# The expert stage of a transformer layer: 46 blocks in another order, the task loop written out, index vectors read in place

**Trace summary.** How to read it: one execution, slowest core, us unless ns; L and a number is a source line. 1 busy time by engine, 2 the same in 40 slices (tenths; PEclk the granted TensorE clock), 3 DMA queues, 4 the chain that set the end, 5 groups by cost and what they waited for, 6 DMA issues and landing times.

```text
span 1490.6 us, 18893 instructions
## 1 busy us (share of the span) xinstructions
PE 1346.0 (90%) x7387; PEld 591.5 (40%) x7387; DVE 288.1 (19%) x539; ACT 203.9 (14%) x348; POOL 131.8 (9%) x247
## 2 busy tenths in 40 slices
PE   2999869757999999999999999999999999999756
PEld 1868748542333333333333333333333333333211
DVE  1633684560000010010001000010000001000026
ACT  3515432200010010000100110000100100001011
POOL 2010030000011011000100100001000000000100
PEclk7799979857999999999999999999999999999966
DMA  9441593459787599999999999999999999999753
GB/s 319 145 144 63 193 354 117 175 218 336 254 293 273 197 328 363 418 356 413 390 417 416 417 418 418 419 417 417 417 418 419 416 416 418 417 418 416 307 195 117
DMA packets 112644, 486.91 MB, mean 327 GB/s; under 512 B 14643, under 2 KB 22842, under 8 KB 79286
## 3 DMA queue, kind: packets, MB, share of 16 engines
q1 hardware_dynamic: 99690, 461.15, 79.1%
q0 software_dynamic: 9824, 21.78, 4.0%
q10 hardware_dynamic: 3076, 3.22, 0.7%
HBM read 473.93 MB, written 19.08 MB: 331 GB/s over the span
## 4 chain that ended last, share of the span: by engine, by line
PE 77%; DMA 9%; DVE 6%; SPq 3%; issue 2%; ACTq 1%; ACT 1%; POOL 0%; DVEq 0%; POOLq 0%
PE psum L1812 40%; PE psum L1826 18%; DMA raw<-in_moe_w_down 5%; PE psum L1499 4%; SPq L424 3%; PE psum L1494 2%; PE psum L1495 2%; PE psum L1496 2%; PE psum L1804 2%; DMA bd_x<-in_lru_wx 1%; PE psum L1648 1%; ACTq L705 1%; DMA raw<-in_w_out 1%; PE psum L1926 1%; DVE acc L1472 1%
## 5 line engine op out<-in xcount | busy, mean ns | idle before, releaser
L1812 PE MATMUL psum<-raw,xa 128*64 128x512 f32 x1536 | 341.4, 597 | 1.0 <-DMA raw<-in_moe_w_up 1.0
L1826 PE MATMUL psum<-raw,aT 128*64 128x512 f32 x1472 | 324.9, 595 | 7.1 <-DMA raw<-in_moe_w_down 6.3
L1812 PE MATMUL psum<-raw,xb 128*64 128x512 f32 x1280 | 284.5, 595 | 0.0
L1416 DVE TENSOR_SCALAR act_t<-psum 128x512 f32<-128x512 f32 x46 | 30.5, 689 | 961.8 <-PE psum L1812 961.8
L1812 PEld LDWEIGHTS psum<-raw,xa 128*64 128x64 f32 x1536 | 106.4, 137 | 208.7 <-issue 204.0
L1826 PEld LDWEIGHTS psum<-raw,aT 128*64 128x64 f32 x1472 | 103.6, 137 | 209.6 <-issue 189.3
L1812 PEld LDWEIGHTS psum<-raw,xb 128*64 128x64 f32 x1280 | 90.2, 137 | 179.4 <-issue 179.4
L929 ACT ACTIVATE glu<-psum 128x512 f32<-128x512 f32 x46 | 25.9, 596 | 309.0 <-PE psum L1812 309.0
L1494 PE MATMUL psum<-hT_hi,w_hi 128*128 128x260 f32 x208 | 59.4, 286 | 0.0
L1495 PE MATMUL psum<-hT_lo,w_hi 128*128 128x260 f32 x208 | 58.8, 283 | 0.0
L1496 PE MATMUL psum<-hT_hi,w_lo 128*128 128x260 f32 x208 | 58.6, 282 | 0.0
(11 more groups left out here) (368 smaller groups left out, 1013.7 us busy)
## 6 DMA issues: line engine op xcount, KB each, us to landing
raw<-in_moe_w_gate SPq DMA_DIRECT2D x128, 1024.0 KB, 19.1
raw<-in_moe_w_up SPq DMA_DIRECT2D x128, 1024.0 KB, 22.1
raw<-in_moe_w_down SPq DMA_DIRECT2D x128, 1024.0 KB, 23.4
raw<-in_ada_w SPq DMA_DIRECT2D x24, 1024.0 KB, 9.1
yrow<-y_scratch SPq DMA_DIRECT2D x4, 2048.0 KB, 9.7
raw<-in_w_in SPq DMA_DIRECT2D x7, 1024.0 KB, 11.6
x<-in_x_prompt SPq DMA_DIRECT2D x2, 2048.0 KB
raw<-in_w_out SPq DMA_DIRECT2D x4, 1024.0 KB, 14.2
```

Of the source, the lines that this page charges most:

```text
L1416: v.tensor_scalar(act_t[:, b, :], bk[bank], 8.0, -6.0, ALU.min, ALU.max).then_inc(u_done, 1)
L1812: last = mm(bk[bank][64 * h:64 * h + 64, :], x[:, 2 * j + kk, at_:at_ + 64], buf(slot)[:, w:w + 512], start=False, stop=(j == 3 and kk == 1))
L1826: last = mm(bk[bank][64 * h:64 * h + 64, :], aT[:, b, k % 4, 64 * (k // 4):64 * (k // 4) + 64], buf(slot)[:, w:w + 512], start=(k == 0), s ...
```

**Timings so far.**

| what | value |
|---|---|
| median of 3 runs | 1494.21 us (1492.57 to 2422.4) |
| profiled execution, own time | 1492.49 us |
| profiled execution, span | 1490.6 us |
| TensorE busy | 1346.0 us, 90% |
| DVE, ACT, POOL busy | 288.1, 203.9 and 131.8 us |
| HBM read | 473.93 MB |
| mean granted TensorE clock | 0.939 |

**Task.**

```python
def moe_ffn(h, router_w, router_b, w_gate, b_gate, w_up, b_up, w_down, b_down):
    ...
    top_v, top_i = lax.top_k(logits, TOP_K)
    top_w = jax.nn.softmax(top_v, axis=-1)
    ...
    xb = x_pad[row_tok].reshape(n_blocks, MOE_BLOCK, D)

    def expert_block(args):
        xblk, e = args
        g = xblk @ w_gate[e] + b_gate[e]
        u = xblk @ w_up[e] + b_up[e]
        g = jnp.minimum(g, SWIGLU_LIMIT)
        u = jnp.clip(u, -SWIGLU_LIMIT, SWIGLU_LIMIT)
        glu = g * jax.nn.sigmoid(SWIGLU_ALPHA * g)
        return ((u + 1.0) * glu) @ w_down[e] + b_down[e]

    yb = lax.map(expert_block, (xb, block_e)).reshape(n_rows, D)
    y = jax.ops.segment_sum(yb.astype(jnp.float32) * row_w[:, None], row_tok, num_segments=T + 1)[:T]
    return y.astype(h.dtype).reshape(B, S, D)
```

**Patch.** The tasks run in the order of `ORDER`, in blocks 2, 2, 1, 1, 2, 1, 1, 1, 1, 2, 2, 2, 2, 2, 1, 1, 2, 2, 1, 1, 1, 1, 3, 1, 1, 1, 1, 3, 1, 1, 1, 1. Every expert keeps its number of blocks, so 46 blocks stay. All 32 tasks are written out on every engine, and the loop is gone. One-block tasks read their rows from `xa`, the others from `xb` and `xc`; two one-block tasks that share a gathered column follow each other. Each set of rows is turned in the task ahead of the one that needs it, the third block of a three-block task one task earlier. Gathers and scatters read their indices straight from `gidx` and `sunit`, with no copy. The scatter indices are now made after the gather indices are released, with a second table `qunit` for blocks of 32 places, of which there are none here. The banks of PSUM are assigned by a task's width. Cut to its core:

```diff
-BLOCKS = (2, 2, 2, 3, 1, 1, 1, 3, 1, 1, 1, 2, 1, 1)
-RANKS = (0, 1, 4, 2, 12, 13, 14, 3, 15, 16, 17, 5, 18, 19)
...
-TURNS = {-1: ((0, 0, 0),), 0: ((1, 1, 1),), 1: ((0, 0, 6),), 2: ((1, 1, 2), (0, 2, 3)), 3: ((1, 0, 14),),
-         4: ((0, 1, 4), (1, 2, 5)), 5: ((0, 0, 15),), 6: (), 7: ((1, 1, 7),), 8: ((0, 0, 16),), 9: (), 10: ((0, 0, 17),),
...
+ORDER = (0, 1, 20, 21, 6, 24, 25, 22, 23, 8, 4, 7, 9, 10, 18, 19, 11, 5, 14, 15, 26, 27, 3, 12, 13, 28, 29, 2, 16, 17, 30, 31)
+
+
+def unit_of(rank):
+
+    return rank + 16 + min(rank - 12, 0) - 2 * (rank < 4) - 2 * (rank < 3)
+
+
+def width_of(rank):
+
+    return 2 + 2 * (rank < 12) + 2 * (rank < 4) - 2 * (rank < 2)
+
+
+WIDTH = [width_of(r) for r in ORDER]
+BLOCKS = {2: (64,), 4: (64, 64), 6: (64, 64, 64)}
+G_BANKS = {2: (0,), 4: (0, 1), 6: (0, 1, 3)}
+U_BANKS = {2: (1,), 4: (4, 5), 6: (4, 5, 2)}
+D_BANKS = {2: (2,), 4: (2, 3), 6: (2, 3, 4)}
+D_EARLY = (1,)
+T_BANKS = (6, 7, 4)
+Y_BUFS, X_BUFS = 5, (1, 2)
+
+
+def plan_turns():
+
+    made, turns = set(), [[] for _ in range(E + 1)]
+    for s, r in enumerate(ORDER):
+        col = unit_of(r) // 2
+        if col not in made:
+            made.add(col)
+            rows = P
+            turns[s].append((col, rows, 0 if WIDTH[s] == 2 else 1))
+        if WIDTH[s] == 6:
+            turns[s - 1].append((col + 1, 64, 2))
+    flat = [(s - 1, t) for s in range(E + 1) for t in turns[s]]
+    return [[(n,) + t for n, (c, t) in enumerate(flat) if c == s - 1] for s in range(E + 1)], [t for _, t in flat]
+
+
+TURNS, GATHERS = plan_turns()
...
-        def tasks(eng, cycle):
-
-            for s in range(PRE):
-                cycle(s, None)
-            with eng.Fori(0, REP) as i:
-                for s in range(PRE, PRE + 3):
-                    cycle(s, i)
...
+                return sp.value_load(task_i[0:1, ORDER[s]:ORDER[s] + 1], min_val=0, max_val=E - 1)
...
+            for s in range(E):
                 if s == 2:
                     sp.wait_ge(tables_done, 1)
-                e = expert(s, i)
...
+            def rows_from(out, index, count, done):
+
+                g.indirect_dma_start(
+                    out=out, out_offset=None, in_=h2_d,
+                    in_offset=bass.IndirectOffsetOnAxis(ap=index, axis=0),
+                    bounds_check=h2_last, oob_is_err=False).then_inc(done, 16)
+
+            def gather(n):
+
+                col, rows, _ = GATHERS[n]
+                rows_from(xrow[0:rows, n % 2, :], gidx[0:rows, col:col + 1], rows, x_rows[n % 2])
+
...
+            def scatter(s):
+
+                unit = unit_of(ORDER[s])
+                for b, w in enumerate(BLOCKS[WIDTH[s]]):
+                    n = blocks_before(s) + b
+                    g.wait_ge(y_a, n + 1)
+                    if w == 64:
+                        rows_to(y_d, sunit[:, (unit + b) // 2, (unit + b) % 2:(unit + b) % 2 + 1], y_last,
+                                yst(n % Y_BUFS), y_out[n % Y_BUFS])
+                    else:
+                        rows_to(y_q, qunit[:, (unit + b) // 2, (unit + b) % 2:(unit + b) % 2 + 1], yq_last,
+                                yst(n % Y_BUFS)[:, 0:256], y_out[n % Y_BUFS])
+
+            g.wait_ge(tables_done, 1)
+            gather(0)
+            gather(1)
+            g.wait_ge(xt_ps, 1)
+            gather(2)
+            g.wait_ge(units_done, 1)
+            for s in range(E):
+                for n, _, _, _ in TURNS[s + 1]:
+                    g.wait_ge(xt_ps, n + 1)
+                    if n + 2 < ALL_TURNS:
+                        gather(n + 2)
+                if s:
+                    scatter(s - 1)
+            scatter(E - 1)
...
-            def gather(b, col, i, per=6):
-
-                at_ = slice(col, col + 1) if i is None else bass.ds(i + col, 1)
-                index(gcur[b], gidx[:, at_], i, per)
-                g.indirect_dma_start(
-                    out=xrow[:, b, :], out_offset=None, in_=h2_d,
-                    in_offset=bass.IndirectOffsetOnAxis(ap=gcur[b][:, 0:1], axis=0),
-                    bounds_check=h2_last, oob_is_err=False).then_inc(x_rows[b], 16)
-
-            def scatter(b, unit, i, per=6):
-
-                if i is None:
-                    src = sunit[:, unit // 2, unit % 2:unit % 2 + 1]
-                else:
-                    src = sunit[:, bass.ds(i + unit // 2, 1), unit % 2]
-                index(scur[b], src, i, per)
-                g.indirect_dma_start(
-                    out=y_d, out_offset=bass.IndirectOffsetOnAxis(ap=scur[b][:, 0:1], axis=0), in_=yst(b),
-                    in_offset=None, bounds_check=y_last, oob_is_err=False).then_inc(y_out[b], 16)
...
             link(v.tensor_copy(sidx[:, :], idx_f[:, :]))
-            for h in range(2):
-                for a in range(2):
-                    link(v.tensor_scalar(sunit[64 * h:64 * h + 64, :, a], idx_f[64 * a:64 * a + 64, :], 2.0, float(h),
-                                         ALU.mult, ALU.add))
             dve.wait_ge(x2_spill, 16 * TT)
             dve.wait_ge(h2_spill[0], 48)
             dve.wait_ge(h2_spill[1], 32)
             v.tensor_scalar(gidx[:, :], sidx[:, :], 2, None, ALU.arith_shift_right).then_inc(tables_done, 1)
             dve.wait_ge(tables_done, 1)
-
-
-            def bias_rows(i, rank, step):
-
-                col = etab[:, rank:rank + 1] if i is None else etab[:, bass.ds(i * step + rank, 1)]
+            for h in range(2):
+                for a in range(2):
+                    link(v.tensor_scalar(sunit[64 * h:64 * h + 64, :, a], idx_f[64 * a:64 * a + 64, :], 2.0, float(h),
+                                         ALU.mult, ALU.add))
+            for a in range(2):
+                for q in range(4):
+                    link(v.tensor_scalar(qunit[32 * q:32 * q + 32, :, a], idx_f[64 * a:64 * a + 32, 0:15], 4.0, float(q),
+                                         ALU.mult, ALU.add))
+            v.sem_inc(units_done, 1)
...
+            turn_rows(0, GATHERS[0][1], 16, None, None)
+            for s in range(E):
+                c0, widths, before = first_chunk(s), BLOCKS[WIDTH[s]], blocks_before(s)
+                pe.wait_ge(sel_done, s + 1)
+                pe.wait_ge(xg_a, turns_before(s))
+                pe.wait_ge(xg_d, turns_before(s))
                 if s >= 3:
-                    pe.wait_ge(y_a, blocks(s, i, 2))
-                project(0, G_BANKS[s], parts_of(s), c0, full(0))
+                    pe.wait_ge(y_a, blocks_before(s - 2))
+                project(0, [bank_of(G_BANKS, s, b) for b in range(len(widths))], widths, parts_of(s), c0, full_at(c0))
                 if s >= 2:
-                    pe.wait_ge(y_a, blocks(s, i, 1))
-                project(1, U_BANKS[s], parts_of(s), c0 + 4, full(4))
-                n = 1 + sum(len(TURNS[t]) for t in range(s))
-                for b, _, _ in TURNS[s]:
-                    rows[0][b] += 1
-                    turn_rows(b, val(16 * rows[0][b], 16, i), val(before, 4, i) if before else None, val(n, 2, i))
-                    n += 1
+                    pe.wait_ge(y_a, blocks_before(s - 1))
                 if s:
-                    pe.wait_ge(glu_done, val(before + BLOCKS[s], 4, i))
-                    pe.wait_ge(aT_a, val(before, 4, i))
-                    down(D_BANKS[s - 1], c0 + 8, full(8))
-                pe.wait_ge(act_done, val(before + BLOCKS[s], 4, i))
-                pe.wait_ge(xg_a, val(n, 2, i))
-                pe.wait_ge(xg_d, val(n, 2, i))
-                turn_act(BLOCKS[s])
-
-            rows[0][0] += 1
-            turn_rows(0, 16, None, None)
-            tasks(pe, cycle)
-            all_blocks, all_turns = sum(BLOCKS[:PRE]) + 4 * REP, 1 + sum(len(TURNS[t]) for t in range(PRE)) + 2 * REP
-            pe.wait_ge(y_a, all_blocks - 1)
-            pe.wait_ge(aT_a, all_blocks)
+                    pe.wait_ge(aT_a, before)
+                project(1, [bank_of(U_BANKS, s, b) for b in range(len(widths))], widths, parts_of(s), c0 + 4, full_at(c0 + 4))
+                for n, _, rows, _ in TURNS[s + 1]:
+                    turn_rows(n % 2, rows, 16 * (n // 2 + 1), before if before else None, n)
+                if s:
+                    pe.wait_ge(glu_done, before + len(widths))
+                    down([down_bank(s - 1, b) for b in range(len(BLOCKS[WIDTH[s - 1]]))], BLOCKS[WIDTH[s - 1]],
+                         c0 + 8, full_at(c0 + 8))
+                pe.wait_ge(act_done, before + len(widths))
+                pe.wait_ge(xg_a, turns_before(s + 1))
+                pe.wait_ge(xg_d, turns_before(s + 1))
+                turn_act(widths)
+            pe.wait_ge(y_a, ALL_BLOCKS - 1)
+            pe.wait_ge(aT_a, ALL_BLOCKS)
             c0 = first_chunk(E)
-            down((3,), c0, lambda j: 16 * ((c0 + j) // NBUF + 1))
+            down([down_bank(E - 1, 0)], (64,), c0, full_at(c0))
```

More of the change, by code:

```diff
@@ L58, with blocks_before, turns_before @@
+TURNS, GATHERS = plan_turns()
+def blocks_before(s):
+    return sum(len(BLOCKS[w]) for w in WIDTH[:s])
+def turns_before(s):
```

(220 more changed lines are left out.)

139 lines of the change are left out of this document (48 added, 91 removed).

**Estimate beforehand.** It took TensorE and the weight stream as almost equally slow in the expert stage, the stream deciding the last passes. Gains of 9, 6 and 2 us sum to 17, 14 kept: 1480 us, range 1470 to 1494.

**Outcome.** New time over old: 0.9887, so faster.

The changed kernel takes 1476.36 us (median of 4 runs, 1475.35 to 1478.34) against 1493.9 us before. The ratio is 0.9887, with a 95% interval of 0.9868 to 0.9907, so it is faster by 1.1%, some 17 us, a change of less than 2%. The span of the profiled execution fell from 1490.6 to 1473.6 us. (One run of before took 2422.4 us; it is left out of the ratio.)

The account below looks back on a forecast made before the run.

Parts of the forecast that it names:

- sum of 17 us: Whole kernel: 9 us of waits, 6 us of doubled turns and 2 us at the start; 14 us of it kept.
- the waits for the weight stream: Last three passes of the old loop: TensorE's waits of 2.7, 3.2 and 3.1 us go, 9 us in all.
- The lead: Expert stage, new order: runs of four single tasks start with the stream's full lead and end with some 10 us.
- The 3 us that it kept back: Runs of single tasks: short waits expected there, so 14 us of the 17 us sum was kept.
- The strongest counter-case: Only half the buffers count as lead: each of four runs of single tasks waits 10 us, about 1520 us.
- Doubled turns: Two turns of rows in one task left a 4.6 us hole; two such places go, 6 us gained.
- Nothing less to multiply or load: Expert stage: TensorE's work stays at 46 blocks; only when the weight stream may run ahead moves.
- The start: Ahead of the first gather: dropped index copies and the later scatter table give an estimated 2 us.

**Why the prediction was right, and where its sizes were off.**

The forecast was 1480 us (1470 to 1494), a change within 2%; 1476.4 us was measured. It said that in the old order the weight stream falls behind TensorE in the last three passes of the loop, and that mixing single tasks (one block) with larger ones keeps the stream ahead to the end. This mechanism held. Its terms had other sizes, and its sum of 17 us, of which it kept 3 back, came near the measured gain in part by luck: it had too little for the waits and nothing for the turns left out, and too much for the doubled turns and the start.

- **The main cause: the waits for the weight stream.** The forecast put 9 us on the last three passes of the old loop. They cost 10.5 us (2.7, 3.2 and 4.7, where it had 3.1 for the last), and all of it went. With the old loop, order and copies left as they were, and only half of each down chunk loaded, the expert stage (first turn of rows to last product) got shorter by 10.4 us and the passes took 90.4, 90.4 and, with the last product, 97.8 us. With the old order put back into the new code, 10.4 us of these waits came back, and the kernel took 1488.5 us. So the order of the tasks made most of the gain, not the written-out loop.
- **The lead.** It said that a run of four singles would start with a full lead and end with 10 us of it. At the first product of the four runs 12, 14, 11 and 11 chunks lay ready, where 16 do while two-block tasks follow one another, and the smallest leads were 5.9 to 7.8 us: enough, but well short of the margin claimed. The 3 us that it kept back for short waits in those runs were not needed, since the trace after shows no wait for a chunk. This is the largest step that missed.
- **The strongest counter-case** was that only half of the 18 buffers count as lead, with 1520 us. It did not come true. With 12 buffers the runs of singles took 27.7 us longer and the kernel 1499.5 us, and with 18 no product waited for a chunk, so the upper third of the buffers does count.
- **Doubled turns.** It read 4.6 us between two products of the kernel before as a hole with 1 us of work, and counted 6 us for two such places. In the 4.6 us lie two turns of 1.1 us each. Before, a second turn in a task waited for the first one's rows to leave PSUM, 2.4 us at one place and 1.2 at the other; together the two places cost 3.7 us beyond the turns themselves, and both waits are gone. They depend on the order: with the old order in the new code they returned.
- **"Nothing less to multiply or load"** missed the turns: 192 transposes instead of 208, two sets of eight, about 1.1 us each, 2.2 us.
- **The start.** It estimated 2 us for the dropped copy and the later scatter table. The first gather is issued 1.9 us earlier (334.11 us instead of 336.01), but takes 9.3 us to its rows instead of 8.7, and the first product begins at 346.31 us instead of 347.57: 1.3 us. With the copies put back TensorE waited 1.3 us longer for the first gather, but the time, 1474.2 us, could not be told from that without them. About 1.0 us is given back at once: the first gate products of the first two tasks took 15.93 and 15.01 us instead of 15.43 and 14.52. The granted clock rises from 0.5 (1.2 GHz) at about 352 us in both kernels (0.52 and 0.55 on the mean of 348 to 352 us, 1.00 behind it), so the earlier start spends more of its first product at the lower level; in the second task the clock falls alike, to 0.72 on the mean of 380 to 386 us, behind a wait of 2.4 us.

The parts make 10.5 + 3.7 + 2.2 + 1.3 - 1.0 = 16.7 us, and the spans differ by 17.0 us. What stays open is the rest that is not the order. The new code with the old order is 4.1 us faster than the kernel before, yet in its profiled execution the stage from the first turn to the last product is as long (1065.0 against 1064.7 us). What two sets of rows fewer save (2.2 us) is lost at its head: the first two gate products took 16.08 and 15.17 us (15.43 and 14.52 before), and behind a second wait of 2.4 us, at 413 us, the granted clock was 0.81 from 416 to 424 us and the down product took 15.15 us instead of 13.95. That stage began 2.3 us earlier, and another 3 us of that execution lie behind it, where the granted clock stood at 0.5 for some 20 us instead of 27. No run took apart whether the code or the single execution makes these two differences.

That both engines stood so close is read from the rate. Both kernels stream at about 417 GB/s whenever buffers are free. The Trainium skill ("DMA: Bandwidth & Descriptors", section "Where 436 GB/s comes from") puts the ceiling of the ports into SBUF at 435 GB/s; the trace lies 4% below it. For transfers from HBM the same section lets a limit of about 358 GB/s bind; the 417 GB/s measured here are above it, and the measurement decides. At 417 GB/s, with the gathers and scatters in it, the old loop brought a chunk every 2.61 to 2.64 us, about 31.5 us a task, and TensorE's 90.4 us for three tasks are 30.1 each.

**What to carry to other kernels.**

Where two engines are nearly equally slow and a pool of buffers lies between them, the mean rates do not tell when one waits for the other: follow the lead, chunk by chunk. Spread the tasks that build a lead (here those of two and three blocks) between those that spend it (the single ones), so that neither the full pool stops the stream early nor the empty one stops the consumer late. Before a loop is blamed for its form, put the old order into the new form: here that one run, at 1488.5 us, separated the two.

**What the runs showed of the hardware that was not expected.**

The first gather is slowed by the weights more than by its preparation. In the changed kernel it is issued at 334.11 us and TensorE starts on its rows at 343.46, while six chunks are loaded at the same moment. With 12 buffers in place of 18 these six loads are not issued then (timeline of that run: start, length, engine and line):

```profile
334.60 1.08 POOL L625 DMA_INDIRECT xrow<-h_scratch,gidx  x1 [43.87 <-DVE gidx L1402]
...
338.78 1.97 PE L1497 MATMUL psum<-ident,xrow 128*128 128x128 f32 x8 [5.47 <-DMA xrow<-h_scratch,gidx]
```

From issue to rows it is 4.2 us instead of 9.4, and the stage began 4.7 us earlier. The Trainium skill ("DMA: Bandwidth & Descriptors", section "Queues, rings and completion order") says that each DMA engine takes turns between the queues that have work for it, a packet at a time. The trace fits that: the gather shares the engines with the stream, and does not wait for all of it, since six chunks at 2.6 us would be 16 us. Whether the changed kernel gains by holding six loads back until the first gather has landed was not tried.
